# Attention inside the feed-forward stages: weighted sums and scores change places in TensorE's order

### Which function is being tuned?

```python
h = h + 0.5 * swiglu_ffn(rms_norm(h), w_gu, w_down)
u = rms_norm(h)
qa, ka, va, qb, kb, vb = split(u @ w_in)            # q and k are normed per head
ya = chunk_band_attention(qa, ka, va, 8, a_bias, None)
yb = chunk_band_attention(qb, kb, vb, 2, b_alibi, sinks)
    # scores = q @ k.T * scale + bias; probs = softmax(scores); out = probs @ v
ga, gb = split(sigmoid(u @ w_gate))
h = h + (ga * (ya @ w_proj_a) + gb * (yb @ w_proj_b)) @ w_out
h = h + 0.5 * swiglu_ffn(rms_norm(h), w_gu2, w_down2)
h = h + sigmoid(rms_norm(h) @ w_ple_gate) * (p @ w_ple_proj)
```

### What was edited?

In TensorE's part of a beat the loop over the weighted sums stands ahead of the call for the scores. No other engine's program, no slot and no buffer is changed.

```diff
                 if k == 0:
                     pe.wait_ge(s_qk, n * 26 + 26)
                     pe.wait_ge(s_vA, n * 8 + 8)
                     pe.wait_ge(s_vD, n * 8 + 8)
+                for f in sums[k]:
+                    weighted(f)
                 if k < len(fs):
                     scores(fs[k])
-                for f in sums[k]:
-                    weighted(f)
```

### What did one profiled run look like?

One profiled execution on the slowest core, in us unless ns is written; L12 is line 12 of the kernel. 1 busy time (PEld: TensorE's weight loads), 2 busy tenths in 40 slices (PEclk: granted clock), 3 DMA queues, 4 the chain that ended last, 5 costly groups with the idle time before them and its releaser, 6 DMA issues.

```text
span 2823.5 us, 50700 instructions; the slowest of 8 cores (2818.6 to 2823.5 us)
## 1 busy us (share of the span) xinstructions
PE 2802.2 (99%) x14312; PEld 1265.9 (45%) x14312; DVE 1617.9 (57%) x2705; ACT 1363.2 (48%) x2201; POOL 660.6 (23%) x609
## 2 busy tenths in 40 slices
PE   9999999999999999999999999999999999999999
PEld 3444454444544444444445444444444444444444
DVE  4446656664465666565664545566565355637556
ACT  3122366642765563444447665254444667434344
POOL 0022210332031331422221032151231123222222
PEclk9999999999999999999999999999999999999999
DMA  9983873365286776445545112534553211225553
GB/s 207 247 166 105 190 206 113 115 147 135 58 193 155 173 171 169 153 142 172 167 157 185 63 66 68 192 115 136 179 175 109 76 61 58 71 75 179 168 179 116
DMA packets 109684, 396.00 MB, mean 140 GB/s; under 512 B 12656, under 2 KB 12656, under 8 KB 109168
## 3 DMA queue, kind: packets, MB, share of 16 engines
q1 hardware_dynamic: 83104, 297.33, 32.7%
q0 software_dynamic: 26320, 95.43, 17.2%
HBM read 346.58 MB, written 100.14 MB: 158 GB/s over the span
## 4 chain that ended last, share of the span: by engine, by line
PE 94%; DVE 1%; issue 1%; DMA 1%; ACT 1%; POOL 0%; SPq 0%; DVEq 0%; ACTq 0%; POOLq 0%
PE ps L1059 23%; PE ps L1085 15%; PE ps L1361 7%; PE ps L1277 6%; PE ps L1384 4%; PE ps L1369 3%; PE ps L1403 3%; PE ps L1218 3%; PE ps L1225 3%; PE ps L1237 3%; PE ps L1230 3%; PE ps L1242 2%; PE ps L1289 2%; PE ps L1202 2%; PE ps L1211 2%; PE ps L1303 2%
## 5 line engine op out<-in xcount | busy, mean ns | idle before, releaser
L1059 PE MATMUL ps<-sb_xn,sb_ring 128*128 128x512 bf16 x3008 | 677.0, 379 | 1.9 <-DVE sb_xn L1741 1.1
L1085 PE MATMUL ps<-sb_act,sb_ring 128*128 128x512 bf16 x1992 | 447.1, 379 | 0.0
L1059 PEld LDWEIGHTS ps<-sb_xn,sb_ring 128*128 128x128 bf16 x3008 | 282.2, 98 | 354.2 <-issue 32.9
L1969 DVE SCALAR_TENSOR_TENSOR sb_h<-ps,sb_h 128x512 f32<-128x512 f32 x384 | 262.2, 690 | 227.9 <-PE ps L1085 185.5
L1677 ACT ACTIVATE sb_P<-ps 128x1024 bf16<-128x1024 f32 (+1 forms) x208 | 207.4, 997 | 215.9 <-PE ps L1303 210.2
L1085 PEld LDWEIGHTS ps<-sb_act,sb_ring 128*128 128x128 bf16 x1992 | 189.0, 98 | 231.5 <-issue 10.8
L816 POOL TENSOR_TENSOR sb_rstd<-sb_rstd,sb_P 128x512 f32<-128x512 f32 x144 | 189.6, 1327 | 299.5 <-ACT sb_P L1460 296.9
L1361 PE MATMUL ps<-sb_xn,sb_ring 128*128 128x512 bf16 x1024 | 231.5, 379 | 0.0
L1277 PE MATMUL ps<-sb_xn,sb_ring 128*128 128x512 bf16 x832 | 195.9, 379 | 0.0
L1741 DVE SCALAR_TENSOR_TENSOR sb_xn<-sb_h,sb_gains,sb_rstd 128x512 bf16<-128x512 f32 x228 | 174.0, 789 | 28.7 <-ACT sb_rstd L1481 28.7
L2054 DVE SCALAR_TENSOR_TENSOR sb_tt<-sb_th,ps 128x512 f32<-128x512 f32 x128 | 87.7, 688 | 154.5 <-PE ps L1369 137.3
(11 more groups left out here) (168 smaller groups left out, 4347.6 us busy)
## 6 DMA issues: line engine op xcount, KB each, us to landing
sb_ring<-wb SPq DMA_DIRECT2D x403, 512.0 KB, 4.1
wb<-sb_ring SPq DMA_DIRECT2D x143, 512.0 KB, 6.7
sb_ring<-w POOLq DMA_DIRECT2D x99, 512.0 KB, 9.7
out<-sb_h POOLq DMA_DIRECT2D x24, 512.0 KB, 3.9
sb_h<-x SPq DMA_DIRECT2D x16, 512.0 KB, 16.8
sb_act<-wb POOLq DMA_DIRECT2D x16, 512.0 KB, 7.9
wb<-sb_act POOLq DMA_DIRECT2D x16, 512.0 KB, 3.9
sb_h<-x POOLq DMA_DIRECT2D x16, 512.0 KB, 7.7
```

What stands on the lines that cost most here:

```text
L1059: mm = pe.matmul(b, lhsT=r[:, e, k, :], rhs=xn[n % 2][:, k, slab(s)], start=(k == 0), stop=(k == 7))
L1085: mm = pe.matmul(b, lhsT=r[:, m % 2, c, :], rhs=act_b[:, 2 * c + s, :], start=(c == 0), stop=(c == nch - 1), skip_group_check=(d < ahead))
L1969: dve.scalar_tensor_tensor(out=h[n % 2][:, m, slab(s)], in0=ps[bank], scalar=0.25 if plain else 0.5, in1=h[n % 2][:, m, slab(s)], op0=ALU. ...
```

### What were the times without the change?

| | us |
|---|---|
| median of 3 runs | 2825.69 (2823.82 to 2826.0) |
| the profiled execution | 2824.72, span of its slowest core 2823.5 |
| spans of the 8 cores | 2818.6 to 2823.5, granted TensorE clock 0.999 to 1.000 |
| TensorE matmuls, busy | 2802.2 (99%) |
| VectorE, ScalarE, GpSimd, busy | 1617.9 (57%), 1363.2 (48%), 660.6 (23%) |
| chain that ended last | 94% TensorE; VectorE, issue, DMA and ScalarE 1% each |

### Did it help?

The edit hardly moved the run time (+0.14%).

The kernel takes 2829.28 us after the change (median of all 23 runs, 2825.69 before); the ratio is 1.0014, with a 95% interval of 1.0007 to 1.002. The medians are then 2828.96 us after (16 runs, 2827.55 to 2831.24) and 2825.18 us before (18 runs, 2823.41 to 2827.12): slower by 3.8 us, 0.13 to 0.14%.

A forecast was written before the change was run, and what follows sets the result against it. TensorE was taken to bound the kernel with work, not waits: under a microsecond to win from waits, no matmul removed, switches equal within 1 to 2 us. Hence no change, 2826.0 us, range 2822.5 to 2830.5.

The forecast's parts named there:

- No matmul removed, and the array's switches cost the same: TensorE, beats with both kinds of work: three switches before and after, about 0.10 us each; error 1 to 2 us over 116 beats.
- With ScalarE free that still fits: Exponential on ScalarE starts 0.3 to 0.8 us later yet fits; it had ended 0.53 us before the next scores.
- The weighted sums need pieces two slots old and come only 0.33 us earlier: Weighted sums on TensorE: use pieces two slots old, start only 0.33 us earlier; listed among waits that could appear.
- The way to slower named in the forecast: ScalarE's sigmoids stand before the exponential; TensorE stalls about 0.3 us in some 25 close pairs, 7 us: 2833 us; slower 0.13.

### Why the prediction held, and which of its steps missed

The forecast was no change, 2826.0 us within 2822.5 to 2830.5; the kernel came out at 2829.28 us, 0.14% slower, inside the range and on its slow side. That is in part luck: the sum had no term for new waits, and nothing in it bounded the dozen that came, which add up to 3.6 us.

**Main cause.** TensorE was slower by new and longer waits, not by work. With the weighted sums first, the scores of a beat, and so the exponential and all that stands behind it on ScalarE and VectorE, come later by the length of the weighted sums: 0.34 us in one beat, 1.1 in another. In most beats there was room for that. At about a dozen places there wasn't, and TensorE stood 3.61 us longer (measured by the distances between matching 128x512 matmuls): 1.36 us in four waits for a bank that a gate product frees, 0.46 in one wait for the last gate product, 0.45 in two waits of scores for their exponential, and 1.38 in five waits of weighted sums for VectorE's factors (three smaller places gave back 0.03). With the old order put back in 14 of the 116 beats that have both scores and weighted sums, these places together stood 0.02 us above the kernel before, and the time was 2824.21 us against 2825.08 before and 2828.96 after; with the new order in those 14 alone they grew by 3.48 us, and the time was 2828.48 us.

**No matmul removed, and the array's switches cost the same: right.** A beat with both kinds of work has three changes of the array's shape either way. The one that couldn't be seen before, weighted sums to scores, was taken as 0.10 us and measured 0.10. Outside the places named, the distances from dense matmul to dense matmul agree within 0.002 us. The Trainium skill, TensorEngine Tiling (Array Packing), Key Properties, says that a change of tiling mode drains TensorE; the trace fits that, with about 0.10 us at each change of shape beyond the columns streamed, in either order.

**"With ScalarE free that still fits": the step that missed.** The forecast let the exponential start 0.3 to 0.8 us later and put the waits from that at nothing. The delay was 0.34 to 1.1 us. The step was judged by one beat whose exponential had 0.53 us of room before the next scores. That is the right check for the scores' bank, and there the loss was small, 0.45 us. But it followed the exponential only as far as the next scores. The chain goes on: exponential, two activations for the denominators, output product, gate product, bank, and in that chain TensorE already waited 0.25 us before the change, so there the 0.34 us were paid in full. At a fifth place, the last gate product, the sigmoid before it came 0.98 us later behind the exponential on ScalarE, and 0.46 us of that were lost. With the gate product moved ahead of the attention work in four beats, the distances of 0.96 and 0.64 us fell to 0.216, and 2.32 us were gone, more than the 1.36 that the change had added. The row for this wait, 0.5 us in two waits on the gate product, stood in the view of waits of the kernel before and was passed over as small. A small wait is not a small risk: it says that there is no slack on that chain.

**"The weighted sums need pieces two slots old and come only 0.33 us earlier": missed for the last attention.** The exponentials move later as well, and with them the squares behind them on ScalarE and GpSimd's adds of these squares. After the change four adds ran back to back for 5.32 us over VectorE's factors, and two factors took 2.83 us instead of 0.82. With the adds cut to 8 of 512 columns the two took 0.75 us, and the five waits for factors were back at their old length, 1.39 us less. The Trainium skill, SBUF — State Buffer, Who interferes with whom, says that a VectorE instruction with two SBUF inputs contends with a GpSimd instruction that reads SBUF. The trace agrees: the factor has two such inputs, and beside the adds it takes up to 1.49 us instead of 0.42.

**The way to slower named in the forecast** was some 25 close pairs of beats with 0.3 us each, as sigmoids delay the exponential: 2833 us. The direction came true but not this way: only two waits of the scores grew, by 0.23 us each, and at the first of them, near 1700 us, no sigmoid held the exponential up: ScalarE had stood idle for 1.15 us until the scores came.

About 0.9 us of difference between the two profiled executions lies behind the attentions (401.3 after against 400.4 us before, means of six cores). It isn't the same from core to core, and no run was spent on it.

### What carries over to other kernels?

When two pieces of work on the bounding engine change places and neither is shortened, ask what hangs on the one that is now later, and follow that chain through the other engines until it comes back to the bounding one; a wait that already stands on it in the trace before, however small, says that there is no slack, and here the delay was paid in full (0.34 us at each of four places). Elsewhere what is lost is the delay less the room: 0.46 of 0.98 us at the last gate product. An in-order engine hides this: the product that freed TensorE's bank had all its inputs, and stood behind attention work that hadn't. Compare two such traces by the distance between matching matmuls rather than by totals: 3.6 us in 2,800 could be put down to a dozen places that way, which totals can't do.

### What did the runs show of the hardware?

- A VectorE product of two bf16 tiles in SBUF (128x512) takes 0.42 us alone and 1.42 and 1.49 us when GpSimd's f32 adds (128x512, 1.33 us each in the mean) run back to back. Both products ended 0.28 us after the add that was running when they began: at 2413.87 and 2415.27, with adds ending at 2413.58 and 2414.99 (core 1).
- A change of the array's shape costs TensorE about 0.10 us at full granted clock between 128x128, 64 rows and 64 columns, in each of the directions seen, and doesn't depend on which of the two attention shapes comes first.
- The distances between matching matmuls repeat: around attention work and projections 195 or more of 218 agree within 0.002 us, from core to core and between the kernels before and after. Where TensorE waits for weights they differ by up to 1.6 us from core to core.
